# Soft attention: order of the units changed, second map's exponentials scaled by VectorE and added to the first map's by GpSimd

**Profile.** One profiled execution on the slowest core, in us unless ns is written; L12 is line 12 of the kernel. 1 busy time (PEld: TensorE's weight loads), 2 busy tenths in 40 slices (PEclk: granted clock), 3 DMA queues, 4 the chain that ended last, 5 costly groups with the idle time before them and its releaser, 6 DMA issues. The chain is left out here.

```text
span 3909.3 us, 40094 instructions
## 1 busy us (share of the span) xinstructions
PE 3215.3 (82%) x14307; PEld 2421.1 (62%) x14307; DVE 1489.7 (38%) x1914; ACT 1110.4 (28%) x1677; POOL 243.3 (6%) x279
## 2 busy tenths in 40 slices
PE   4994659999389999993999478962796789999998
PEld 3882556667345555552788366741794668888786
DVE  2996561113323333334000422368334443333334
ACT  3123541112233333334121543330011432222232
POOL 0220000000100000001221000100000000000000
PEclk8996889999699999996999775565577989999999
DMA  2115002102389999983211101100000311111122
GB/s 77 38 44 172 1 1 66 47 16 86 115 313 343 335 344 334 341 323 140 59 43 31 60 11 28 27 3 11 12 0 14 121 43 54 43 53 43 39 95 75
DMA packets 267644, 391.13 MB, mean 100 GB/s; under 512 B 34001, under 2 KB 150792, under 8 KB 267560
## 3 DMA queue, kind: packets, MB, share of 16 engines
q1 hardware_dynamic: 246344, 339.06, 25.7%
q0 software_dynamic: 9392, 29.99, 2.3%
q10 hardware_dynamic: 11824, 21.00, 1.4%
HBM read 334.33 MB, written 55.68 MB: 100 GB/s over the span
## 5 line engine op out<-in xcount | busy, mean ns | idle before, releaser
L1743 PE MATMUL banks<-h_hi,u_w_hi 128*128 128x512 f32 x704 | 274.8, 390 | 10.6 <-DVE u_w_lo L1777 10.6
L1744 PE MATMUL banks<-h_lo,u_w_hi 128*128 128x512 f32 x704 | 274.6, 390 | 0.0
L1745 PE MATMUL banks<-h_hi,u_w_lo 128*128 128x512 f32 x704 | 274.4, 390 | 0.0
L1381 PE MATMUL banks<-e_wg,e_xT 128*128 128x512 f32 x512 | 227.6, 598 | 1.2 <-ACT e_xT L1411 1.2
L1381 PE MATMUL banks<-e_wu,e_xT 128*128 128x512 f32 x512 | 224.9, 592 | 0.0
L485 DVE SCALAR_TENSOR_TENSOR conv<-x_first,vectors,conv 128x1024 f32<-128x1024 f32 x120 | 183.8, 1531 | 9.0
L1451 DVE TENSOR_TENSOR e_wd_lo<-e_wd,e_wd_hi 128x1024 fp32r<-128x1024 f32 x128 | 148.2, 1220 | 95.7 <-ACT e_wd_hi L1423 95.7
L1381 PEld LDWEIGHTS banks<-e_wu,e_xT 128*128 128x128 f32 x512 | 97.3, 190 | 122.5 <-issue 122.5
L1381 PEld LDWEIGHTS banks<-e_wg,e_xT 128*128 128x128 f32 x512 | 98.0, 192 | 112.9 <-issue 110.5
L1743 PEld LDWEIGHTS banks<-h_hi,u_w_hi 128*128 128x128 f32 x704 | 132.6, 188 | 38.6 <-issue 11.0
L1423 ACT ACTIVATE e_wd_hi<-e_wd 128x1024 fp32r<-128x1024 f32 x128 | 124.7, 1045 | 110.4 <-DVE e_y L1461 110.2
(11 more groups left out here) (519 smaller groups left out, 6747.1 us busy)
## 6 DMA issues: line engine op xcount, KB each, us to landing
e_wg<-in_w_gate_e_dram SPq DMA_DIRECT2D x32, 2048.0 KB, 8.9
e_wu<-in_w_up_e_dram SPq DMA_DIRECT2D x32, 2048.0 KB, 16.3
e_wd<-in_w_down_e_dram SPq DMA_DIRECT2D x32, 2048.0 KB, 14.1
yT<-in_ffn_w_up_dram SPq DMA_DIRECT2D x44, 512.0 KB, 3.9
expert_results<-nothing SPq DMA_DIRECT2D x1, 16384.0 KB, 50.1
expert_results<-e_y ACTq DMA_DIRECT2D x32, 512.0 KB, 7.1
fd_w<-in_ffn_w_down_dram SPq DMA_DIRECT2D x44, 256.0 KB, 2.6
z_w<-in_w_in_dram SPq DMA_DIRECT2D x19, 512.0 KB, 3.8
```

The costliest lines, as they stand in the source:

```text
L1381: mm = nc.tensor.matmul(bank, xT[:, b, k, :], w[:, b, k, :], start=(k == 0), stop=(k == KT - 1))
L1743: nc.tensor.matmul(bank, w_hi[:, up, k, :], h_hi[:, k, tokens], start=(k == 0), stop=False)
L1744: nc.tensor.matmul(bank, w_hi[:, up, k, :], h_lo[:, k, tokens], start=False, stop=False)
L1745: mm = nc.tensor.matmul(bank, w_lo[:, up, k, :], h_hi[:, k, tokens], start=False, stop=(k == KT - 1))
```

**Old kernel.**

| what | value |
|---|---|
| median of three runs | 3895.23 us |
| the profiled execution's own time | 3911.31 us |
| its span | 3909.3 us |
| mean granted TensorE clock | 0.863 of full |
| PE / DVE / ACT / POOL busy, whole span | 82% / 38% / 28% / 6% |
| "da": 378 to 562 us of the span, PE / DVE / ACT / POOL busy | 112.85 / 112.19 / 97.45 / 0.00 us |
| "fx": 2215 to 2312 us of the span, PE / DVE / ACT / POOL busy | 75.94 / 36.75 / 54.02 / 1.02 us |

**Reference program.**

```python
# first block, 4 heads, 2 maps of 64 channels per head, values of 128 channels
s = einsum("bqhcd,bkhcd->bhcqk", qi, k) * scale
s = where(mask, s, -inf)
p = softmax(s, axis=-1)
a = p[:, :, 0] - lam * p[:, :, 1]
o = einsum("bhqk,bkhe->bqhe", a, v)
...
# second block, 4 heads of 64 channels
s = einsum('bqhd,bkhd->bhqk', qi, k) + cqi[..., :, None] - c_keys[:, :, None, :]
s = where(kpos[None, :] <= pi[:, None], s, -inf)
o = einsum('bhqk,bkhd->bqhd', softmax(s, axis=-1), v)
```

**Modification.** The operands of the next pair are made in three pieces (256, 256 and 512 columns), spread over the units around the end of a pair. The next unit's scores are made in one order everywhere: the second map's of u + 1 ahead of the transposes of u, the first map's of u + 2 behind them. ScalarE makes both exponentials of u + 1 before it copies the transposes of u. In "da" the one VectorE instruction that scaled and added becomes two: VectorE scales the second map in place, and GpSimd adds it to the first.

```diff
-    pieces = ((0, 2 * P), (2 * P, S))
+    pieces = ((0, 2 * P), (2 * P, HALF), (HALF, S))
+    starts = {0: 0, 2: 1, 4: 2}
...
+        if paired:
+            @block.gpsimd
+            def _(pool):
+                for u, (i, t) in enumerate(units):
+                    n = (t + 1) * P
+                    pool.wait_ge(rated, u + 1)
+                    nc.gpsimd.tensor_tensor(exps_of(u, 0, n), exps_of(u, 0, n), exps_of(u, 1, n), ALU.add).then_inc(combined, 1)
...
@@ TensorE
-                if t in (0, 2):
-                    pe.wait_ge(lo_made, 4 * i + 2 * (t > 0) + x + 1)
+                if t in starts:
+                    pe.wait_ge(lo_made, 6 * i + 2 * starts[t] + x + 1)
...
-            for x in range(2):
-                scores(0, x)
-            for u, (i, t) in enumerate(units):
-                ahead = u + 1 if u + 1 < len(units) else None
-                if t < NT - 1:
-                    scores(ahead, 0)
-                    scores(ahead, 1)
+            for u, x in ((0, 0), (0, 1), (1, 0)):
+                scores(u, x)
+            for u in range(len(units)):
+                if u + 1 < len(units):
+                    scores(u + 1, 1)
                 turn_weights(u)
+                if u + 2 < len(units):
+                    scores(u + 2, 0)
                 if u:
                     weigh(u - 1)
-                if t == NT - 1 and ahead:
-                    scores(ahead, 0)
-                    scores(ahead, 1)
...
@@ ScalarE
             for u, (i, t) in enumerate(units):
-                if t < NT - 1:
-                    exps(u + 1, 0)
-                    keep_turned(u)
-                    exps(u + 1, 1)
-                    continue
-                if i + 1 < pairs:
-                    round_off(i + 1, 0)
+                if t == NT - 2:
+                    round_off(i + 1, 0, 0)
+                if u + 1 < len(units):
+                    for x in range(2):
+                        exps(u + 1, x)
                 keep_turned(u)
-                if i + 1 < pairs:
-                    exps(u + 1, 0)
-                    round_off(i + 1, 1)
-                    exps(u + 1, 1)
+                if t == NT - 2:
+                    round_off(i + 1, 0, 1)
+                if t == NT - 1:
+                    for x in range(2):
+                        round_off(i + 1, 1, x)
+                if t < 2:
+                    round_off(i, 2, t)
...
@@ VectorE
-            def combine(u):
+            def rate(u):
...
                 if paired:
                     nc.vector.tensor_scalar(factor[:, t:t + 1], mass[:, 0, t:t + 1], share[:, 1, t:t + 1], K.lam[:], ALU.mult, ALU.mult)
                     dve.drain()
-                    nc.vector.scalar_tensor_tensor(exps_of(u, 0, n), exps_of(u, 1, n), factor[:, t:t + 1], exps_of(u, 0, n),
-                                                   ALU.mult, ALU.add).then_inc(combined, 1)
+                    nc.vector.tensor_scalar(exps_of(u, 1, (t + 1) * P), exps_of(u, 1, (t + 1) * P), factor[:, t:t + 1], None,
+                                            ALU.mult).then_inc(rated, 1)
...
-            for x in range(2):
-                peaks(0, x)
+            for u, x in ((0, 0), (0, 1), (1, 0)):
+                peaks(u, x)
             for u, (i, t) in enumerate(units):
-                if t < NT - 1:
-                    peaks(u + 1, 0)
-                    combine(u)
-                    peaks(u + 1, 1)
-                    if u:
-                        finish(u - 1)
-                    continue
-                combine(u)
-                if i + 1 < pairs:
-                    remainders(i + 1, 0)
-                finish(u - 1)
-                if i + 1 < pairs:
-                    peaks(u + 1, 0)
-                    remainders(i + 1, 1)
-                    peaks(u + 1, 1)
+                rate(u)
+                if t == NT - 2:
+                    remainders(i + 1, 0, 0)
+                if u + 1 < len(units):
+                    peaks(u + 1, 1)
+                if u + 2 < len(units):
+                    peaks(u + 2, 0)
+                if u:
+                    finish(u - 1)
+                if t == NT - 2:
+                    remainders(i + 1, 0, 1)
+                if t == NT - 1:
+                    for x in range(2):
+                        remainders(i + 1, 1, x)
+                if t < 2:
+                    remainders(i, 2, t)
```

More of the change, by code:

```diff
@@ L677, in soft_attention @@
             last_chunk[u, x] = len(chunks)
-    hi_made, lo_made, filled, scored, peaked, exped, combined, turned, kept, weighed, finished = (K.sem(f"{tag}_{n}") for n in
-        ("hi_made", "lo_made", "filled", "scored", "peaked", "exped", "combined", "turned", "kept", "weighed", "finished"))
+    hi_made, lo_made, filled, scored, peaked, exped, rated, combined, turned, kept, weighed, finished = (K.sem(f"{tag}_{n}") for n in
+        ("hi_made", "lo_made", "filled", "scored", "peaked", "exped", "rated", "combined", "turned", "kept", "weighed", "finished"))
     decay_landed = K.sem(f"{tag}_decay_landed") if decay is not None else None
@@ L701, in out_bank, with last_score @@
             return K.ps[:, 6 + u % 2, 0:outs * dv]
+        def last_score(i, x):
+            return 2 * (NT * i + NT - 1) + x + 1
         def exps_of(u, x, n):
             return exps_room[u % 2][x][:, 0:n]
+        if paired:
[5 more added lines that the diff above has]
+                    nc.gpsimd.tensor_tensor(exps_of(u, 0, n), exps_of(u, 0, n), exps_of(u, 1, n), ALU.add).then_inc(combined, 1)
         if decay is not None:
@@ L712, in _ @@
                         if i:
-                            pool.wait_ge(scored, 2 * (NT * i - 1) + x + 1)
+                            pool.wait_ge(scored, last_score(i - 1, x))
                         pool.dma_start(k2[(1 - x) * HD:(1 - x) * HD + 2, x, :], decay[2 * i + x]).then_inc(decay_landed, 16)
@@ L779, in _, with round_off @@
         def _(act):
-            def round_off(i, piece):
+            def round_off(i, piece, x):
                 cols = slice(*pieces[piece])
-                for x in range(2):
[L783 to L789, removed]
+                if i >= pairs:
+                    return
+                if i and piece == 0:
+                    act.wait_ge(scored, last_score(i - 1, x))
+                nc.scalar.activation(k1[own(x), x, cols], k_tiles[own(x), i, cols], ACT.Copy)
+                nc.scalar.activation(q1[own(x), x, cols], q_tiles[own(x), i, cols], ACT.Copy)
+                if decay is not None:
+                    nc.scalar.activation(q2[own(x), x, cols], q_tiles[own(x), i, cols], ACT.Copy)
+                nc.scalar.activation(k1[other(x), x, cols], k_tiles[own(x), i, cols], ACT.Copy).then_inc(hi_made, 1)
             def exps(u, x):
@@ L809, in _ @@
             for piece in range(2):
-                round_off(0, piece)
+                for x in range(2):
+                    round_off(0, piece, x)
             for x in range(2):
@@ L813, in _, with remainders @@
             for u, (i, t) in enumerate(units):
-                if t < NT - 1:
-                    exps(u + 1, 0)
-                    keep_turned(u)
-                    exps(u + 1, 1)
-                    continue
-                if i + 1 < pairs:
-                    round_off(i + 1, 0)
-                keep_turned(u)
-                if i + 1 < pairs:
-                    exps(u + 1, 0)
-                    round_off(i + 1, 1)
-                    exps(u + 1, 1)
+                if t == NT - 2:
[3 more added lines that the diff above has]
+                        exps(u + 1, x)
+                keep_turned(u)
+                if t == NT - 2:
[5 more added lines that the diff above has]
+                    round_off(i, 2, t)
         @block.vector
         def _(dve):
-            def remainders(i, piece):
+            def remainders(i, piece, x):
                 cols = slice(*pieces[piece])
[L831 to L835, removed]
+                if i >= pairs:
+                    return
+                dve.wait_ge(hi_made, 6 * i + 2 * piece + x + 1)
+                nc.vector.tensor_tensor(k2[own(x), x, cols], k_tiles[own(x), i, cols], k1[own(x), x, cols].bitcast(F32), ALU.subtract)
+                nc.vector.tensor_tensor(q1[other(x), x, cols], q_tiles[own(x), i, cols], q1[own(x), x, cols].bitcast(F32),
+                                        ALU.subtract).then_inc(lo_made, 1)
             def peaks(u, x):
@@ L840, in peaks @@
                 nc.vector.tensor_reduce(low[:, x, t:t + 1], score_bank(x, (t + 1) * P), AX, ALU.max, negate=True).then_inc(peaked, 1)
-            def combine(u):
+            def rate(u):
                 i, t = units[u]
-                n = (t + 1) * P
                 dve.wait_ge(exped, 2 * u + 2)
@@ L871, in _ @@
             for piece in range(2):
-                remainders(0, piece)
-            for x in range(2):
-                peaks(0, x)
+                for x in range(2):
```

(27 more changed lines are left out.)

**Predicted.** It took no engine as full in "da", but a loop of scores, maximum, exponentials, combination and transposes in which TensorE waits. Gains 29 - 4 + 3 + 10 = 38 us, so 3895 - 38 = 3857 us, range 3832 to 3882.

**Outcome.** Slower: a run takes 1.6% more time than it did.

| | before | changed |
|---|---|---|
| median, us | 3898.97 (4 runs, 3892.44 to 3909.40) | 3967.86 (4 runs, 3954.45 to 3968.86) |
| ratio to before | | 1.0157, 95% interval 1.0137 to 1.0177 |
| span of the profiled execution, us | 3909.3 | 3967.2 |
| "da", first scores to first transposes of the next stage, us | 377.0 to 575.1: 198.1 | 376.3 to 625.3: 249.0 |
| "fx", first scores to first maximum of the next stage, us | 2211.5 to 2326.9: 115.4 | 2260.9 to 2385.5: 124.6 |

The change made the kernel 1.6% slower by that ratio; the two medians lie 68.9 us apart. "da" lost 50.9 us and "fx" 9.2, 60.1 together, of which all else gave back 2.2: the spans differ by 57.9 us.

A forecast was written before the change was run, and what follows sets the result against it.

The forecast's parts named there:

- a loop over the engines bounds the stage: In "da" no engine is full (TensorE busy 112.85 of 184 us); a loop from scores to transposes makes TensorE wait.
- The gaps between pairs: Waits while the next pair's operands are made: three of 7 us in "da", one of 8 in "fx", 29 us recovered.
- 4 given back: About 4 us of the recovered gaps come back, since the same operand copies now sit between exponentials.
- 3 saved at the start: 3 us saved, as fewer operands are made before the first unit.
- The longer combination: In "da", scaling plus GpSimd's addition take about 1.1 us more at the mean width, 35 us over 32 units.
- That latency isn't all paid: In "da", scores run ahead of and behind the transposes and VectorE is free 0.47 us earlier, hiding part of the 35 us.
- 10 us gained on the period: In "da", tile 7's period falls from 6.3 to 5.9 us; some 0.3 us per unit takes 10 of 41.8 us waiting.
- a gap of 8 us recovered: In "fx", one gap of 8.0 us between pairs, within 12.9 us of waiting for exponentials, counted as recovered.
- The named way to the other side: GpSimd's addition, stretched by shared SBUF traffic, is paid every unit: 35 us and some 10 more against 29, near 3910 us.

**Why the prediction was wrong.**

It forecast 3857 us (3832 to 3882), faster; the kernel takes 3968, 1.6% slower. The main cause is GpSimd's addition on a serial loop of the stage "da" (the first attention call): 50.6 us of that stage hang on the split of the combination into VectorE's scaling and GpSimd's addition, as the stage takes 249.0 us with it and 198.4 us with the same order and one VectorE instruction. Most of the rest are 9.2 us of "fx", lost by the place of ScalarE's copies.

- **That a loop over the engines bounds the stage, and that its gain or loss goes to the end.** Right. "da" and "fx" (the second attention call) gave +50.9 and +9.2 us, and the spans differ by 57.9 us.
- **The gaps between pairs, 29 us recovered, 4 given back, 3 saved at the start.** The gaps did shrink: TensorE's wait for exponentials ahead of scores in "da" went from 28.8 to 2.3 us, and that for operands from 4.0 to 10.9. But the 4 us given back were far too few. Call a turn the time from the start of one tile's combination on VectorE to that of the next. With the new order alone, the three turns from one pair to the next are 15.6 us shorter in sum and those within pairs 20.9 us longer, and "da" takes 198.4 us against 198.1. Beside the split the order is worth 17.1 us of "da": 266.1 us in the old order, 249.0 in the new. Of the 3 us at the start, 0.7 are seen: the first scores begin at 376.3 us in place of 377.0.
- **The longer combination, 35 us of latency over 32 units.** Right in size: 35.5 us by the durations, 38 with the hand-overs. With GpSimd adding 128 columns of each tile only, "da" fell by 37.6 us.
- **"That latency isn't all paid", and 10 us gained on the period.** This is the step that failed, and it turned the sign. I took the period as half of TensorE's work plus the latency from scores to transposes, with the scaling starting as soon as the exponentials were done; for tile 7 that gave 5.9 us. Measured from the scaling of tile 6 to that of tile 7, the turn is 9.3 us in the first three pairs and 6.1 in the last, where no operands for a next pair are made; the kernel before, put at 6.3, has 4.6 us in three pairs and 6.0 in one. In the queue the scaling of a unit stands behind the maximum of the unit after and the output scaling of one two before, and both wait for matmuls behind the transposes. At tile 4 it came 3.68 us after its exponentials were done, so scaling, addition, transposes, scores, maximum and output scaling ran one after another, and the added time was paid in full. Only moving the scaling ahead of those two instructions took "da" from 249.0 to 183.8 us. In that queue the split costs 9.5 us (183.8 against 174.3 with one VectorE instruction), and "da" is 14.3 us shorter than before: the overlap that I had assumed exists in that queue, and not in the one that I forecast.
- **The clock, not in the sum.** The stage lost 12.6 us beyond the 38 of added durations. TensorE's busy time for the same matmuls went from 124.0 to 143.5 us as the split came in, at a mean granted clock of 0.71 for 0.79, with its two levels at 1.2 and 2.4 GHz. With the additions cut to 128 columns it went back to 132.6 us (0.73), and with the full additions and the scaling moved earlier to 124.2 us (0.80). So the clock was lower where the waits were longer, and GpSimd working beside TensorE did not lower it.
- **"fx", a gap of 8 us recovered.** Wrong by sign, 9.2 us lost. I did not look at where ScalarE's copies went. Behind both exponentials of the next unit they hold back the second half of the transposes, by 2.65 us at tile 7. Put between them again, "fx" takes 104.2 us in place of 124.6, and 11.2 less than before: with the copies there, the new order does gain. In the changed kernel the loss shows as busy time of TensorE (86.1 us before, 96.6 changed, at a clock of 0.76 for 0.80); its waits in sum stayed the same (29.3 and 28.1 us).
- **The named way to the other side**, GpSimd's latency paid in every unit, 45 us against 29 recovered, was the right mechanism; "slower" had a chance of 0.04. Its 3910 us was too little, as most of the recovery did not reach the end, the clock fell, and "fx" lost too. The addition was not stretched by VectorE's SBUF traffic: 2.34 us at 1,024 columns, against 2.40 elsewhere in the kernel before.

The slower outcome does not need the new order: with the old order and the split alone the kernel takes 3971.08 us (1.5% above before) and "da" 266.1. That the loop was serial in the old order too is read from the program and was not tested by a run. Left open: how much of the 12.6 us is the clock alone, as no run held the clock fixed; why the one instruction placed earlier, 15.1 us shorter than before in the two stages, is only 3.9 us shorter in total; and what the scaling moved earlier and the copies put back give together, which wasn't tried.

**What to carry to other kernels.**

Before a latency is called hidden, write down each engine's queue in order and follow one unit round: if the instruction that starts the long operation stands behind one that waits for that operation's result of the unit before, the latency is paid in full, however far ahead other engines run. Here the same split, with its 45 us of GpSimd work, cost 50.6 us with the scaling in one place of VectorE's queue and 9.5 us in another. Before a reordering that closes visible gaps is counted as a gain, look at the loop between the gaps as well: here the gaps became 15.6 us shorter and the turns between them 20.9 us longer. A copy that frees a double buffer belongs ahead of work that nobody waits for yet: moving it there gave "fx" 20.4 us.

**What the runs showed of the hardware.**

- Waits can cost twice, as TensorE's clock can fall with them. In "da" the same matmuls were busy 117.3 us at a mean granted clock of 0.84, 124.0 at 0.79, 143.5 at 0.71 and 150.4 at 0.69. In the new order the clock fell as the stage grew longer: 0.83 in 174.3 us, 0.80 in 183.8, 0.79 in 198.4, 0.73 in 211.4 and 0.71 in 249.0. The length alone doesn't set it: the old order had 0.84 in 198.1 us. A 512-column scores matmul (the first of each two) took 480 ns on average before and 643 ns after.
- The recurrent stage far behind the change, whose instructions are the same in all kernels, took 180.0 us at a mean clock of 0.73 in the profile before, and 166.6 to 166.8 us at 0.79 to 0.80 in three others (the new order with one VectorE instruction, the scaling moved earlier, and both), with TensorE busy all the time. Stage times, not spans, are to be compared where a difference of 14 us matters: with the scaling moved earlier the span is 15.8 us below that of before, and 13 us of it are this.
- GpSimd's in-place fp32 addition took 0.45 us at 128 columns and 2.34 at 1,024, VectorE's in-place scaling by a value per row 0.29 and 0.75 us.
